# The output projection of a second attention begun with the finished heads, and attention tiles taken in pairs of heads

## What was changed

The tiles are taken in pairs, the two heads of one row block of q and k together for one block of queries, and four tables say after which half each pair's scores, transposes and products with v are issued, and after which half a pair of heads has its output rows turned. The norm of two heads is done as soon as both query blocks of them are done, with a reciprocal root computed on VectorE by a bit estimate and three refining steps. The turned rows go to buffers of their own (`at_h`, `at_l`), and the projection takes its halves in `ROWS_ORDER`, by pairs of heads, so that the first halves need only the first heads. On ScalarE and VectorE the tile work of step n-1 stands behind the split of step n while the projections run, and `kvq_out` stands one step later than before. The diff is cut: longer stretches of removed lines, which the kernel above shows, are left out, and so are the places where only `MIX` became `sum_banks(name)`, with `MIX1 = [[bank[1], bank[0]], [bank[2], bank[7]]]` for this layer, and a helper `pairs_at(table, n)` that lists the entries of a table equal to n.

```diff
@@ -86,7 +86,13 @@
 KVQ = [("v", 0), ("k", 0), ("q", 0), ("k", 1), ("q", 1), ("v", 1), ("k", 2), ("q", 2), ("v", 2),
        ("k", 3), ("q", 3), ("v", 3)]
-TILE_AFTER = [6, 7, 8, 9, 10, 12, 13, 15, 16, 17, 19, 20, 22, 23]
+KVQ_HALVES = 24
+SCORES2_AFTER = [6, 8, 10, 12, 16, 18, 22, 23]
+TURNED2_AFTER = [8, 10, 12, 14, 18, 20, 24, 26]
+VALUES2_AFTER = [9, 11, 13, 15, 19, 21, 25, 27]
+SUB_AFTER = [14, 19, 24, 29]
+ROWS_ORDER = [(0, 0), (0, 1), (1, 0), (1, 1), (0, 2), (1, 2), (0, 3), (1, 3)]
 PASS = 48
@@ -555,14 +566,20 @@
             else:
                 eng.wait_ge(normed, norm_pair(name, 3))
+        def sum_banks(name):
+            return {"mix0": MIX, "mix1": MIX1}[name] if name.startswith("mix") else FFN
         def sum_is_done(eng, name, tt, c):
             if name.startswith("ffn"):
                 eng.wait_ge(row_bank, SUMS[name] + 2 * tt + c + 1)
             elif tt == 0:
                 eng.wait_ge(row_bank, SUMS[name] + c + 1)
+            elif name == "mix0":
+                eng.wait_ge(half_done, 2 * C0["pw2"] + 4 * (c + 1))
             else:
-                eng.wait_ge(half_done, 2 * C0["pw2" if name == "mix0" else "w_o"] + 4 * (c + 1))
+                eng.wait_ge(half_done, 2 * C0["w_o"] + ROWS_ORDER.index((c, 3)) + 1)
         def halves_ahead(name, j):
@@ -616,6 +633,18 @@
             home = cen if name.startswith("mix") else k2
             return home.rearrange("p a b -> p (a b)").rearrange("p (t d) -> p t d", t=TT)
+        at_h = yl[:, 0:2, :].rearrange("p a d -> p (a d)").rearrange("p (k t) -> p k t", t=T)
+        at_l = yl[:, 2:4, :].rearrange("p a d -> p (a d)").rearrange("p (k t) -> p k t", t=T)
+        root_bits = small[:, 34:38]
+        root_near = small[:, 38:42]
+        root_step = small[:, 42:46]
+        def sub_banks(hp):
+            if hp < 3:
+                return [bank[7][:, 0:T], bank[7][:, T:HALF]]
+            return [bank[5][:, 0:T], bank[6][:, 0:T]]
         def quarter(x, tt, c):
@@ -1304,70 +1335,100 @@
                                      [v[:, k, :] for v in (xh, xl)], k == 0, k == DT - 1)
                 last.then_inc(half_done, 1)
-            def scores2(i):
...
+            def scores2(p):
+                hp, qt = divmod(p, TT)
+                n = (qt + 1) * P
+                evacuated(pe, kvq_unit("q", hp))
+                pe.wait_ge(s_read, n1 + 2 * p)
                 for c in range(2):
-                    ft = c * 4 + hd // 2
...
+                    for a in range(2):
+                        row, ft = slice(a * HD, (a + 1) * HD), c * 4 + hp
+                        last = nc.tensor.matmul(bank[3 + a][:, c * T:c * T + n],
+                                                q2[row, ft, qt * P:(qt + 1) * P], k2[row, ft, 0:n],
+                                                start=True, stop=True)
+                        if c == 1:
+                            last.then_inc(s_ready, 1)
+            def transposes2(p):
+                pe.wait_ge(o_done, n1 + 2 * p)
+                for a in range(2):
+                    pe.wait_ge(p_ready, n1 + 2 * p + a + 1)
+                    for kt in range(p % 2 + 1):
+                        last = nc.tensor.transpose(bank[5 + a][:, kt * P:(kt + 1) * P],
+                                                   pr2[:, a, 0, kt * P:(kt + 1) * P], ident)
+                    last.then_inc(t_ready, 1)
+            def values2(p):
+                hp, qt = divmod(p, TT)
+                evacuated(pe, kvq_unit("v", hp))
+                for a in range(2):
+                    hd = 2 * hp + a
+                    pe.wait_ge(pt_ready, n1 + 2 * p + a + 1)
+                    for kt in range(qt + 1):
+                        last = nc.tensor.matmul(bank[5 + a][:, T:T + P], pt2[:, a, kt * P:(kt + 1) * P],
+                                                v2[:, kt, hd * P:(hd + 1) * P],
+                                                start=(kt == 0), stop=(kt == qt))
+                    last.then_inc(pv_done, 1)
+            def turn_sub(hp):
+                pe.wait_ge(sub_scaled, hp + 1)
+                evacuated(pe, kvq_unit("v", min(hp + 1, 3)))
+                for a in range(2):
+                    hd = 2 * hp + a
+                    for qt in range(TT):
+                        last = nc.tensor.transpose(sub_banks(hp)[a][:, qt * P:(qt + 1) * P],
+                                                   o_rows(qt)[:, hd * P:(hd + 1) * P], ident)
+                last.then_inc(sub_t, 1)
+            def tile_work(n):
+                for p in pairs_at(VALUES2_AFTER, n):
+                    values2(p)
+                for p in pairs_at(TURNED2_AFTER, n):
+                    transposes2(p)
+                for p in pairs_at(SCORES2_AFTER, n):
+                    scores2(p)
+                for hp in pairs_at(SUB_AFTER, n):
+                    turn_sub(hp)
+            def begin_rows(c):
+                for tt in range(TT):
+                    nc.tensor.matmul(MIX1[tt][c][:, :], zeros[:, :],
+                                     zeros[:, :].unsqueeze(1).broadcast_to([P, 4, P]),
+                                     start=True, stop=False, skip_group_check=True)
+                    add_rows(MIX1[tt][c], h, alpha_i[:, :], tt, c)
+            def attn_rows(n):
+                c, kp = ROWS_ORDER[n]
+                w = [v.rearrange("p (k n) -> p k n", k=2) for v in arrived(2 * C0["w_o"] + n)]
+                if c == 0:
+                    pe.wait_ge(x_ready, 4 * SPLITS["at_out"] + kp + 1)
+                for tt in range(TT):
+                    for k in (2 * kp, 2 * kp + 1):
+                        last = three(MIX1[tt][c][:, :], [v[:, k, tt * P:(tt + 1) * P] for v in (at_h, at_l)],
+                                     [v[:, k % 2, :] for v in w], False, k == DT - 1, skip_group_check=True)
+                    if kp == 3 and tt == 0:
+                        last.then_inc(row_bank, 1)
+                last.then_inc(half_done, 1)
+            for n in range(KVQ_HALVES):
+                kvq_half(n // 2, n % 2)
+                tile_work(n)
+            for unit in (kvq_unit("k", 3), kvq_unit("q", 3)):
                 evacuated(pe, unit)
-            clear_rows(MIX)
...
+            begin_rows(0)
+            for n in range(8):
+                if ROWS_ORDER[n] == (1, 0):
+                    pe.wait_ge(x_ready, 4 * SPLITS["at_out"] + 3)
+                    begin_rows(1)
+                attn_rows(n)
+                tile_work(KVQ_HALVES + n)
             experts(1)
@@ -1865,58 +1926,68 @@
                 free(ins, unit)
             def exp2(i):
-                n = (i % 2 + 1) * P
+                p, a = divmod(i, 2)
+                n = (p % 2 + 1) * P
                 sc.wait_ge(max_ready, n1 + i + 1)
                 if i >= 2:
                     sc.wait_ge(t_ready, n1 + i - 1)
                 for c in range(2):
-                    ins = act_(pr2[:, i % 2, c, 0:n], sc2[:, i % 2, c, 0:n], ACT.Exp,
-                               bias=neg_max[:, i % 2 * 2 + c:i % 2 * 2 + c + 1],
-                               accum_out=denom[:, i % 2 * 2 + c:i % 2 * 2 + c + 1])
+                    ins = act_(pr2[:, a, c, 0:n], sc2[:, a, c, 0:n], ACT.Exp,
+                               bias=neg_max[:, a * 2 + c:a * 2 + c + 1],
+                               accum_out=denom[:, a * 2 + c:a * 2 + c + 1])
                 ins.then_inc(exp_done, 1)
             def copy_t2(i):
-                n = (i % 2 + 1) * P
+                p, a = divmod(i, 2)
+                n = (p % 2 + 1) * P
                 sc.wait_ge(t_ready, n1 + i + 1)
                 if i >= 2:
                     sc.wait_ge(pv_done, n1 + i - 1)
-                act_(pt2[:, i % 2, 0:n], bank[5 + i % 2][:, 0:n], ACT.Copy).then_inc(pt_ready, 1)
+                act_(pt2[:, a, 0:n], bank[5 + a][:, 0:n], ACT.Copy).then_inc(pt_ready, 1)
             def out2(i):
-                hd, qt = i // 2, i % 2
+                p, a = divmod(i, 2)
+                hp, qt = divmod(p, TT)
+                hd = 2 * hp + a
                 sc.wait_ge(pv_done, n1 + i + 1)
-                src = bank[5 + i % 2][:, T:T + P]
-                act_(sq2[:, i % 2, 0:P], src, ACT.Square, scale=rden2[:, i, 0:1],
+                src = bank[5 + a][:, T:T + P]
+                act_(sq2[:, a, 0:P], src, ACT.Square, scale=rden2[:, i, 0:1],
                      accum_out=sumsq[:, i:i + 1])
                 act_(o_rows(qt)[:, hd * P:(hd + 1) * P], src, ACT.Copy,
                      scale=rden2[:, i, 0:1]).then_inc(o_done, 1)
-            def tile_step(i):
...
+            def sub_high(hp):
+                sc.wait_ge(sub_t, hp + 1)
+                for a in range(2):
+                    ins = act_(at_h[:, 2 * hp + a, :], sub_banks(hp)[a], ACT.Copy, scale=sub_g)
+                ins.then_inc(xh_ready, 1)
+            def tile_work(n):
+                for p in pairs_at(VALUES2_AFTER, n):
+                    out2(2 * p)
+                    out2(2 * p + 1)
```

(148 more changed lines are left out.)

## What the kernel has to compute

```python
def diff_attention(x, k1, k2, v, w_q, lam_params, subln_g, w_o, rel_bias, layer_idx):
    ...
        def probs(qb, k):
            s = jnp.einsum("bhqd,bhkd->bhqk", qb, k).astype(jnp.float32) * scale + bias
            return jax.nn.softmax(jnp.where(causal, s, -jnp.inf), axis=-1)

        a = probs(qb1, k1) - lam * probs(qb2, k2)
        return jnp.einsum("bhqk,bhkv->bhqv", a.astype(v.dtype), v)
    ...
    of = out.astype(jnp.float32)
    of = of * lax.rsqrt(jnp.mean(jnp.square(of), -1, keepdims=True) + LN_EPS) * subln_g.astype(jnp.float32)
    of = of * (1.0 - lambda_init)
    return of.astype(x.dtype).reshape(bsz, seq, V_WIDTH) @ w_o

# in second_block, for the last layer:
x = layer_norm(ALPHA * x + mix, ln_mix_g[l], ln_mix_b[l])
ffn = grouped_moe(x, router_w, router_bias, moe_w_gate[l], moe_w_up[l], moe_w_down[l])
x = layer_norm(ALPHA * x + ffn, ln_ffn_g[l], ln_ffn_b[l])
```

## The kernel as it stood

| | before |
|---|---|
| median of 3 runs | 2204.57 us |
| profiled execution, its time | 2204.61 us |
| its span | 2202.8 us |
| mean granted TensorE clock | 0.976 |
| TensorE (PE) busy | 2112.6 us (96%) |
| VectorE (DVE) busy | 1593.2 us (72%) |
| ScalarE (ACT) busy | 1295.9 us (59%) |

### Profiler output for the unedited kernel

The page is one execution under the profiler, slowest core; times in us unless marked ns, Lnnn a source line. Parts: engine busy times, 40 slices in busy tenths (PEclk is TensorE's granted clock), DMA queues, the critical chain, the costliest instruction groups (busy, mean ns, idle before and its releaser), DMA issues. The chain is left out here.

```text
span 2202.8 us, 36763 instructions
## 1 busy us (share of the span) xinstructions
PE 2112.6 (96%) x12918; PEld 1876.2 (85%) x12918; DVE 1593.2 (72%) x2335; ACT 1295.9 (59%) x1991; POOL 14.7 (1%) x35
## 2 busy tenths in 40 slices
PE   7999998999999999999999899899999998999998
PEld 6999987999999999888888697778887896788886
DVE  4665466589987888555555498599998564799996
ACT  4334544444557777444444555488886564688884
POOL 1000000000000000000000000000000000000000
PEclk8999999999999999999999999899999998899999
DMA  5445523455554444555555431299998541499994
GB/s 187 169 160 168 171 77 115 165 177 184 181 172 137 142 141 138 193 194 194 190 192 195 146 115 67 68 347 364 367 361 318 174 140 49 161 366 362 367 364 173
DMA packets 119652, 437.94 MB, mean 199 GB/s; under 512 B 13482, under 2 KB 13525, under 8 KB 118896
## 3 DMA queue, kind: packets, MB, share of 16 engines
q1 hardware_dynamic: 117504, 426.82, 55.4%
q0 software_dynamic: 2032, 9.54, 1.3%
HBM read 432.63 MB, written 3.67 MB: 198 GB/s over the span
## 5 line engine op out<-in xcount | busy, mean ns | idle before, releaser
L530 ACT ACTIVATE wh<-ring 128x1024 fp32r<-128x1024 f32 x812 | 856.7, 1059 | 549.4 <-PE bank L779 542.0
L536 DVE TENSOR_TENSOR lows<-ring,wh 128x1024 fp32r<-128x1024 f32 x372 | 454.3, 1224 | 316.6 <-ACT wh L530 315.4
L777 PE MATMUL bank<-xh,wh 128*128 128x256 f32 x2080 | 602.3, 290 | 24.2 <-DVE xl L588 13.1
L778 PE MATMUL bank<-xl,wh 128*128 128x256 f32 x2080 | 591.9, 285 | 0.0
L536 DVE TENSOR_TENSOR wl<-ring,wh 128x1024 fp32r<-128x1024 f32 x440 | 530.9, 1223 | 81.9 <-ACT wh L530 75.9
L779 PE MATMUL bank<-xh,lows 128*128 128x256 f32 x1824 | 519.5, 285 | 0.0
L777 PE MATMUL bank<-wh,xh 128*128 128x512 f32 (+1 forms) x1232 | 469.8, 381 | 3.9 <-DVE xl L2515 1.3
L779 PE MATMUL bank<-wh,xl 128*128 128x512 f32 (+1 forms) x1232 | 465.3, 378 | 0.0
L777 PEld LDWEIGHTS bank<-xh,wh 128*128 128x128 f32 x2080 | 402.7, 194 | 29.6 <-issue 23.3
L778 PEld LDWEIGHTS bank<-xl,wh 128*128 128x128 f32 x2080 | 402.7, 194 | 2.5 <-issue 2.4
L779 PEld LDWEIGHTS bank<-xh,lows 128*128 128x128 f32 x1824 | 353.4, 194 | 0.0
(11 more groups left out here) (330 smaller groups left out, 2086.5 us busy)
## 6 DMA issues: line engine op xcount, KB each, us to landing
ring<-in_weights SPq DMA_DIRECT2D x812, 512.0 KB, 4.2
bias_rows<-big POOLq DMA_DIRECT2D x1, 1536.0 KB, 6.3
h<-in_x POOLq DMA_DIRECT2D x1, 1024.0 KB, 8.4
big<-in_keys POOLq DMA_DIRECT2D x1, 1024.0 KB, 5.4
kept_h<-big POOLq DMA_DIRECT2D x1, 1024.0 KB, 5.0
h<-kept_h POOLq DMA_DIRECT2D x1, 1024.0 KB, 5.0
pre_t<-in_last POOLq DMA_DIRECT2D x1, 1024.0 KB, 5.0
att_t<-bias_rows POOLq DMA_DIRECT2D x8, 128.0 KB, 2.4
```

The source lines that it names most:

```text
L530: nc.scalar.activation(hi, ring[:, x % RING, :], ACT.Copy).then_inc(hi_ready, 1)
L536: nc.vector.tensor_tensor(lo, ring[:, x % RING, :], hi.bitcast(F32), ALU.subtract)\
L777: nc.tensor.matmul(out, w[0], x[0], start=start, stop=False, **kw)
L778: nc.tensor.matmul(out, w[0], x[1], start=False, stop=False, **kw)
```

## A guess before measuring

TensorE was taken to set the pace until the last projection matmul, then the round trip PE, VectorE, ScalarE. Added about 35 us, removed 9, gives 26 slower, less 3 for overlap: 2228 us, range 2209 to 2246.

## On the chip

Change in run time: +1.6%.

The changed kernel takes 2239.47 us (median, 2236.7 to 2244.74) beside 2204.33 us for the kernel before in the same sessions: 1.0159 times as long, 95% interval 1.0134 to 1.0185. The profiled execution took 2236.7 us, with a span of 2234.9 us and a mean granted clock of 0.973.

A forecast was written before the change was run, and what follows sets the result against it.

The forecast's parts named there:

- Copies late for the products with v: In the projections, values2 finds its copy missing behind ScalarE's weight split: about 1.6 us, six times, 9.5 us.
- Scores waiting for the evicted q: In the projections, a new head pair's scores wait for the split and eviction of q: 1.6 us, four times, 6.5.
- Probabilities late for the transposes: In the projections, transposes two halves after their scores find the probabilities late: 2 us twice, 4 us.
- The head-pair norm on VectorE: 14 small operations and two scalings, 3.6 us, hold up the next pair's scores or the last: some 3 us three times, 9.
- the four terms for the projections: Waits for copies 9.5, for evicted q 6.5, for probabilities 4, and for the head-pair norm 9 us.
- the 3 us that were taken off for overlap: Some of the added waits were expected to overlap, taking 3 us off the 26 us slowdown.
- What was removed: After the last projection matmul, 21.1 us hold about 12 us of full-clock work, so about 9 can go.
- two new waits: In the output projection, the wait for the third pair costs 3 us and that for the fourth 3.
- The strongest way to the other side: ScalarE and VectorE keep ahead, only the removed tail counts, and the kernel takes 2196 us; chance of faster 0.10.

## Review

### Why the prediction was right in its direction and range, and where its steps missed

The measured 2239.5 us lies inside the forecast range of 2209 to 2246, 11.5 us above the forecast of 2228.

**The main cause.** On ScalarE and VectorE the change put the attention's work of step n-1 behind the weight split of step n (on VectorE all of it but the bias and the maximum, which stand ahead), and ScalarE's split waits until TensorE has finished half n. Everything that TensorE wants right after half n is therefore made only after it. In the kernel before, ScalarE's work of step n stood right behind the split of step n and ahead of that of step n+1, so it did not wait for a further half. In the projections, where TensorE had been idle for 0.2 of 85.8 us, it became idle for 31.0 of 124.7 us. With that order reversed on both engines, and all operations of the change kept, the kernel took 2199.3 us, 40 us less than as changed and 0.9973 times the kernel before (0.9954 to 0.9992). The order alone is thus the whole of the loss; how much of it is VectorE's by itself was not measured. The Trainium skill, page PSUM — Partial Sum Buffer, section Engine vs sequencer instructions, states that the queues of ScalarE and VectorE are strict FIFO. The traces agree: in the changed kernel ScalarE once stood idle for 2.39 us with a finished pair's outputs waiting behind the split.

**Copies late for the products with v: right.** Forecast was 1.6 us, six times, 9.5 in all; measured 9.1 in six waits.

**Scores waiting for the evicted q: right but a little large.** Forecast 1.6 us four times, 6.5; measured 5.1 in three waits of 1.7. The second head pair's wait is hidden behind a longer one: its scores come right after transposes that waited 2.9 us. And it was not worth its size: with the eviction alone moved ahead, the waits went and the kernel took 2241.8 us, no less than as changed, as the last scores then waited 3.6 us for VectorE in place of 0.8 and the output part ran longer.

**Probabilities late for the transposes: right.** Forecast 4, measured 4.2 us.

**The head-pair norm on VectorE, 3 us three times, 9 in all: this step failed.** With the reciprocal root left out, the changed kernel took 2238.7 us and the attention and output projection together still 164.8 us. Only 2.2 us of waits went, and TensorE was busy for 2.1 us more. The last scores waited 0.8 us where the forecast had some 3 at three places: the norm's 3.6 us mostly passed while TensorE computed or waited for ScalarE. Only with ScalarE's work moved ahead did the same cut bring 10.4 us (2224.3 to 2213.7 us), and with VectorE's order mended as well the full norm fitted in.

**A wait that the forecast left out: the transposes of a pair wait for the outputs of the pair before, 11.7 us in four waits.** They reuse its banks. The output work stands behind split and eviction like the copies, so each wait is 2.9 us or more. It is the largest of all, and more than fills the place of the norm in the sum. That the total came within 11.5 us is therefore in part luck: a term of 9 us, of which about 2 were there, stood in for 11.7 that were not foreseen.

**The clock was left out too.** With gaps of 1.5 to 3 us every few microseconds the mean granted clock in the projections fell from 1.00 to 0.92. The same 694 matmuls were busy for 93.8 us there and for 82.1 us at a clock of 1.00 with the order reversed on both engines, so the lower clock cost about 11.7 us. Beside the kernel before (85.7 us at 1.00) TensorE was busy for 8.1 us more, since the changed kernel's own work in this stretch is 3.6 us less: cheaper scores, partly taken up by the turned rows of two head pairs that moved in.

**What the forecast is short of.** These 8.1 us, 1.8 us of added idle time above the four terms for the projections (30.8 beside 29) and the 3 us that were taken off for overlap (the measured 30.8 are net of it already), less 1.0 us more gained behind the projections, make 11.9, about the 11.5 us between forecast and measurement.

**What was removed: right in its size.** A gain of 9 us in the part behind the projections, less 3 and 3 for two new waits, makes 3; measured 4.0 (44.1 to 40.1 us), with waits of 4.0 and 1.9. With the order mended on both engines that part took 36.0 us, 8.1 less than before.

**The strongest way to the other side** was that the two engines keep ahead after all, which would give 2196 us. They did not as the change was written. With the order reversed on both they nearly did: TensorE was idle for 6.5 us in the projections and the kernel took 2199.3 us.

### What to carry to other kernels

In a pipeline of queues in order, look at what each piece of urgent work stands behind. A refill for four steps ahead whose buffer comes free only when the other engine ends its present step belongs behind the work that this engine wants at that moment, on every engine that has a copy of the loop: here the move on ScalarE alone gave back 15 to 19 us of the 35 lost, the move on both engines 40 us.

Busy time does not show this: VectorE and ScalarE were busy for 84.0 and 70.6 us in the slow order and for 83.8 and 70.5 us in the good one. And a cost that lies beside a longer delay can test as nothing until the delay is gone: leaving the root out of the norm changed the time by 0.8 us with ScalarE's order as changed and by 10.6 us with it reversed. Such costs have to be tried both with and without the first suspect.

### What the runs showed that was not expected

The scores of two heads in rows 0 to 63 and 64 to 127, issued in turn, take as long as those of one head. One head, in the kernel before:

```profile
1800.36 0.71 PE L1315 MATMUL bank<-att_t 64*128 64x128 f32 x4
...
1804.32 1.13 PE L1315 MATMUL bank<-att_t 64*128 64x256 f32 x4
```

Two heads, in the run with both engines' order mended:

```profile
1749.44 0.71 PE L1347 MATMUL bank<-att_t 64*128 64x128 f32 x8
...
1756.15 1.13 PE L1347 MATMUL bank<-att_t 64*128 64x256 f32 x8
```

Twice the records in 0.71 and 1.13 us; in both kernels the first matmul behind them starts 0.64 and 1.06 us after the first of them. By these rows the pairing saves 4 x 0.71 + 4 x 1.13 = 7.4 us over the eight pairs (6.8 by the starts), an estimate, since no run undoes the pairing alone. The Trainium skill, page TensorE: Matmul & The Clock Gate, section Part 3: Packing small matmuls — row/col tiling, states that matmuls in different row groups run concurrently in the array; the trace agrees for two groups of 64 rows.

The same matmuls got different clocks. The changed kernel's projections were granted a mean of 0.83 of full speed in some stretches of 10 us (the levels are 1.2 and 2.4 GHz), with gaps of up to 3.0 us that begin 5 to 9 us apart. The kernel with both engines' order reversed has three gaps of 1.1 to 3.0 us there and a few under 0.5, and was granted 1.00 throughout. One such stretch of each, the changed kernel first:

```profile
1770.00:1780.00 10.00, 8.43 (x61) 7.97 (x60) 4.27 (x11) 3.13 (x11) 0.00 (x0) 0.83 0.23 73
```

```profile
1770.00:1780.00 10.00, 10.00 (x84) 9.46 (x84) 8.71 (x26) 5.08 (x17) 0.00 (x0) 1.00 0.32 107
```
